# Two expert layers: 128 tokens apart in both, activations stationary against V, gates stored by groups of four tiles

## What was changed

In both layers 128 tokens stand apart and 384 go through TensorE. In `sums_of` the activations become the stationary operand, one block of 128 tokens at a time, and half a V tile of 512 columns moves: 3 blocks, 3 products and 2 halves are 18 matmuls to a tile, where there were 24. The sum comes out with tokens on partitions and is added to X from PSUM; the copies and transposes at the end are gone, and so are the spreading and folding of the two halves in layer 0. The gate matrix lies in memory as (group of four tiles, partition, 32-token chunk, 4 x 32): a load is one run per partition, and a store is 32 runs of 512 bytes per partition. The tile `other` gives way to a tile `pad` that nothing uses.

```diff
-APART = [P // 2, P]
+APART = P
...
-    T0 = FEW = APART[l]
-    halves = P // FEW
+    T0 = APART
     N = T - T0
-    NBT, NH = N // BT, N // HT
-    HS = SLOTS // halves
+    NBT, NH, NB = N // BT, N // HT, N // P
     NG, VR = 3, 3
-    JOIN0 = 10 if halves > 1 else 6
+    JOIN0 = 6
...
-        rows_here = lambda c: 32 * (sum(len(range(c % NG, SLOTS * few // P, NG)) for few in APART[0:l]) + c // NG + 1)
+        rows_here = lambda c: 32 * (l * len(range(c % NG, SLOTS, NG)) + c // NG + 1)
         joins = {}
-        for c in range(HS):
-            joins.setdefault(JOIN0 + (c * 7 // 4 if halves > 1 else c * 15 // 16), []).append(c)
+        for c in range(SLOTS):
+            joins.setdefault(JOIN0 + c * 15 // 16, []).append(c)
         fw = lambda t: t[:].rearrange("p k e -> p (k e)")
         dot_bank = lambda n: psum[:, n % 2, :]
         list_bank = lambda tb: psum[:, 6 + tb % 2, :]
+        sum_bank = lambda b, half: psum[:, 2 + 2 * b + half, :]
...
                 def store_gates(c):
                     sp.wait_ge(s["gate_copied"], 2 * c + 2)
-                    sp.dma_start(tile_at(gates_dram, c), held[c % 2][:].rearrange("p i t -> p (i t)")).then_inc(gate_out[c % 2], 16)
+                    sp.dma_start(gates_dram[:, :, c, :].rearrange("g p x -> p g x"),
+                                 held[c % 2][:].rearrange("p (g r) t -> p g (r t)", r=GE)).then_inc(gate_out[c % 2], 16)
...
-                        sp.dma_start(gate[g % 2][:].rearrange("p c r t -> p c (r t)"),
-                                     gates_dram.rearrange("c p (i t) -> p c i t", t=HT)[:, 0:NH, g * GE:(g + 1) * GE, :].rearrange("p c i t -> p c (i t)")
-                                     ).then_inc(g_in[g % 2], 16)
+                        sp.dma_start(gate[g % 2][:].rearrange("p c r t -> p (c r t)"),
+                                     gates_dram[g][:, 0:NH, :].rearrange("p c x -> p (c x)")).then_inc(g_in[g % 2], 16)
...
-                if halves > 1:
-                    sp.wait_ge(s["joined"], HS)
-                    sp.dma_start(other[0:FEW], acc[FEW:]).then_inc(s["folded"], 16)
...
-                    for k in range(KD):
-                        k = (k + 2) % KD if n == 0 else k
-                        if n == 0 and k == 0:
-                            pe.wait_ge(s["gelu_done"], PK)
-                        for x, (w, q) in enumerate([(vh, al), (vl, ah), (vh, ah)]):
-                            mm = nc.tensor.matmul(psum[:, k, 0:N], w[p][:, k * P:(k + 1) * P], q[p][:], start=(n == 0 and x == 0), stop=(n == PK - 1 and x == 2))
+                    for b in range(NB):
+                        for x, (w, q) in enumerate([(vh, ah), (vl, ah), (vh, al)]):
+                            for half in range(2):
+                                mm = nc.tensor.matmul(sum_bank(b, half), q[p][:, b * P:(b + 1) * P], w[p][:, half * W:(half + 1) * W],
+                                                      start=(n == 0 and x == 0), stop=(n == PK - 1 and x == 2))
                         if n == PK - 1:
-                            mm.then_inc(s["bank_done"], 1)
+                            mm.then_inc(s["block_done"], 1)
                     if n < PK - 1:
                         mm.then_inc(s["y_mm"], 1)
...
-                for half in range(2):
-                    pe.wait_ge(s["y_copied"], 2 * half + 2)
-                    pe.wait_ge(s["y_copied_v"], 2 * half + 2)
-                    for b in range(TB):
-                        for k in range(4):
-                            mm = nc.tensor.transpose(psum[:, 4 * half + b, k * P:(k + 1) * P], ys[half][:, k, b * P:(b + 1) * P], m.ident[:])
-                        mm.then_inc(s["y_turned"], 1)
...
-                for k in range(0, KD, 2):
-                    a.wait_ge(s["bank_done"], k + 1)
-                    a.copy(ys[k // 4][:, k % 4, T0:], psum[:, k, 0:N]).then_inc(s["y_copied"], 1)
...
-                for half in range(2):
-                    v.memset(ys[half][:, :, 0:T0], 0.0).then_inc(s["few_in"], 1)
-                v.wait_ge(s["joined"], HS)
-                if halves > 1:
-                    v.wait_ge(s["folded"], 16)
-                for i, x in enumerate((acc, other)[0:halves]):
-                    v.tensor_tensor(m.X[0:FEW, 0, :], m.X[0:FEW, 0, :], x[0:FEW], ALU.add).then_inc(s["few_in"], 1)
-                    v.wait_ge(s["few_in"], i + 3)
-                for k in range(1, KD, 2):
-                    v.wait_ge(s["bank_done"], k + 1)
-                    v.tensor_copy(ys[k // 4][:, k % 4, T0:], psum[:, k, 0:N]).then_inc(s["y_copied_v"], 1)
-                for half in range(2):
-                    for b in range(TB):
-                        v.wait_ge(s["y_turned"], TB * half + b + 1)
-                        x = m.X[:, b, half * W:(half + 1) * W]
-                        v.tensor_tensor(x, psum[:, 4 * half + b, :], x, ALU.add).then_inc(s["x_added"], 1)
+                v.wait_ge(s["joined"], SLOTS)
+                v.tensor_tensor(m.X[:, 0, :], m.X[:, 0, :], acc[:], ALU.add).then_inc(s["x_added"], 1)
+                for b in range(NB):
+                    v.wait_ge(s["block_done"], b + 1)
+                    for half in range(2):
+                        x = m.X[:, b + 1, half * W:(half + 1) * W]
+                        v.tensor_tensor(x, sum_bank(b, half), x, ALU.add).then_inc(s["x_added"], 1)
 
 
 def final_stage(nc, m, io):
...
-    m.gates_dram = nc.dram_tensor("gates_by_token", (T // 32, P, P * 32), F32, kind="Internal").ap()
+    m.gates_dram = nc.dram_tensor("gates_by_group", (PK // GE, P, T // 32, GE * 32), F32, kind="Internal").ap()
```

More of the change, by code:

```diff
@@ L1692, in experts_stage @@
                                    "gate_out0", "gate_out1", "v_in0", "v_in1", "v_in2", "g_in0", "g_in1", "d_in0", "d_in1", "v_hi", "v_lo", "gated",
-                                   "act_hi", "act_lo", "y_mm", "bank_done", "x_added",
-                                   "picked", "spread", "weighed_few", "joined", "few_in", "folded", "y_copied", "y_copied_v", "y_turned", *TableWork.SEMS) as s:
+                                   "act_hi", "act_lo", "y_mm", "block_done", "x_added",
+                                   "picked", "weighed_few", "joined", *TableWork.SEMS) as s:
         sb = lambda n, sh, dt=F32: ctx.enter_context(buffer(nc, n, sh, dt))
@@ L1708, in experts_stage @@
             own = tmp("own", [P, P])
-            ids_b = tmp("ids_b", [P, 2, HS], U32)
-            w_b = tmp("w_b", [P, HS])
             iota = tmp("iota", [P, P])
@@ L1737, in experts_stage @@
         acc = sb("acc", [P, D])
-        other = sb("other", [P, D])
-        ys = [x[:].rearrange("p a b c -> p (a b c)").rearrange("p (k t) -> p k t", k=4) for x in scratch]
+        pad = sb("pad", [P, D])
         vv = [sb(f"v{i}", [P, D]) for i in range(VR)]
@@ L1800, in _ @@
                         store_gates(c)
[L1801 to L1804, removed]
                     if n == V0:
@@ L1846, in _ @@
                 pool.wait_ge(s["picked"], 1)
-                if halves > 1:
-                    pool.wait_ge(s["spread"], 32)
                 pool.wait_ge(s["dot_mm"], PK)
@@ L2065, in pick_few @@
                     o3 = out3[0]
[L2066 to L2073, removed]
+                    st.link(v.scalar_tensor_tensor(flat[:], o3[:, 0, :], float(P), o3[:, 1, :], ALU.mult, ALU.add))
+                    st.then(v.tensor_scalar(pick[:, 0, :], flat[:], float(row0 * P), None, ALU.add))
+                    st.then(v.tensor_scalar(pick[:, 1, :], flat[:], float(T), token[:], ALU.mult, ALU.add))
+                    st.then(v.tensor_copy(pick_w[:], o3[:, 2, :]))
                     st.settle()
@@ L2077, in join @@
                 def join(c):
-                    if c == 0 and halves > 1:
-                        v.wait_ge(s["spread"], 32)
                     v.wait_ge(m.rows_picked[c % NG], rows_here(c))
```

## What the kernel has to compute

```python
u = u_tab[ii]
act = jax.nn.gelu(jnp.einsum('bthkd,btd->bthk', u, hh).astype(F32)) * gg
vv = v_tab[ii]
return jnp.einsum('bthk,bthkd->btd', act.astype(h.dtype), vv)
```

## Baseline

| | |
|---|---|
| median of 3 runs | 4990.21 us (4982.97 to 5015.07) |
| span of the profiled execution | 4991.8 us |
| TensorE matmul busy | 4595.1 us, 92% |
| VectorE busy | 2772.5 us, 56% |
| ScalarE busy | 1725.3 us, 35% |
| matmuls of V (`sums_of`), three groups of 2048 recorded each | 721.4, 719.3 and 719.3 us |
| gate loads from memory, each 896 KB by the page | 32 listed |

### One profiled run, no edit

The page is one execution under the profiler, slowest core; times in us unless marked ns, Lnnn a source line. Parts: engine busy times, 40 slices in busy tenths (PEclk is TensorE's granted clock), DMA queues, the critical chain, the costliest instruction groups (busy, mean ns, idle before and its releaser), DMA issues. The chain is left out here.

```text
span 4991.8 us, 57557 instructions
## 1 busy us (share of the span) xinstructions
PE 4595.1 (92%) x23016; PEld 3903.8 (78%) x23016; DVE 2772.5 (56%) x4603; ACT 1725.3 (35%) x2143; POOL 649.4 (13%) x460
## 2 busy tenths in 40 slices
PE   5699788879999999999999997898999999999998
PEld 4577666657888888898997775675778888899998
DVE  6422545337975542688663226353589554258887
ACT  3323223233335552332333232223333455233333
POOL 0000210000210000122210003000012000035553
PEclk9899889999999999999999998898999999999999
DMA  4322124212445565787873221312224455479997
GB/s 178 146 96 110 47 73 141 101 44 76 142 143 196 203 211 184 244 270 243 272 250 116 87 106 70 93 68 85 89 94 145 167 204 204 154 269 336 339 333 261
DMA packets 341656, 822.34 MB, mean 165 GB/s; under 512 B 28496, under 2 KB 197200, under 8 KB 322704
## 3 DMA queue, kind: packets, MB, share of 16 engines
q1 hardware_dynamic: 307600, 717.89, 42.1%
q0 software_dynamic: 33792, 100.79, 5.6%
HBM read 658.36 MB, written 155.71 MB: 163 GB/s over the span
## 5 line engine op out<-in xcount | busy, mean ns | idle before, releaser
L1903 PE MATMUL psum<-al,vh 128*128 128x448 f32 (+1 forms) x2048 | 721.4, 352 | 33.3 <-DVE al L2124 29.6
L1903 PE MATMUL psum<-ah,vh 128*128 128x448 f32 (+1 forms) x2048 | 719.3, 351 | 0.0
L1903 PE MATMUL psum<-ah,vl 128*128 128x448 f32 (+1 forms) x2048 | 719.3, 351 | 0.0
L2010 DVE TENSOR_TENSOR ul<-u,uh 128x1024 fp32r<-128x1024 f32 x256 | 365.1, 1427 | 625.0 <-ACT uh L1935 622.6
L306 DVE TENSOR_TENSOR w_lo<-w,w_hi 128x1024 fp32r<-128x1024 f32 x200 | 244.2, 1224 | 729.1 <-ACT w_hi L301 727.9
L1869 PE MATMUL psum<-h_lo,uh 128*128 128x512 f32 x2048 | 517.1, 395 | 15.0 <-DVE ul L2010 15.0
L1966 ACT CAST vh<-v 128x1024 fp32r<-128x1024 f32 x256 | 269.2, 1051 | 710.6 <-PE psum L1903 608.5
L1869 PE MATMUL psum<-h_hi,ul 128*128 128x512 f32 x2048 | 508.1, 390 | 0.0
L1869 PE MATMUL psum<-h_hi,uh 128*128 128x512 f32 x2048 | 505.8, 389 | 0.0
L2122 DVE TENSOR_TENSOR vl<-v,vh 128x1024 fp32r<-128x1024 f32 x256 | 313.4, 1224 | 266.0 <-ACT vh L1966 254.1
L1869 PEld LDWEIGHTS psum<-h_lo,uh 128*128 128x128 f32 x2048 | 381.4, 189 | 94.3 <-DVE ul L2010 17.4
(11 more groups left out here) (430 smaller groups left out, 6865.1 us busy)
## 6 DMA issues: line engine op xcount, KB each, us to landing
u<-in_peer_u SPq DMA_DIRECT2D x256, 512.0 KB, 3.8
v<-in_peer_v SPq DMA_DIRECT2D x256, 512.0 KB
gelu_of_dots<-ge SPq DMA_DIRECT2D x256, 256.0 KB, 2.1
gates_by_token<-held SPq DMA_DIRECT2D x26, 2048.0 KB, 7.5
act<-gelu_of_dots SPq DMA_DIRECT2D x32, 896.0 KB
gate<-gates_by_token SPq DMA_DIRECT2D x32, 896.0 KB
w<-in_w_fm SPq DMA_DIRECT2D x12, 2048.0 KB, 8.0
w<-in_w_gate SPq DMA_DIRECT2D x12, 2048.0 KB, 7.9
```

The costliest lines, as they stand in the source:

```text
L1903: mm = nc.tensor.matmul(psum[:, k, 0:N], w[p][:, k * P:(k + 1) * P], q[p][:], start=(n == 0 and x == 0), stop=(n == PK - 1 and x == 2))
L2010: v.tensor_tensor(fw(ul[r]), u[r][:], fw(uh[r]).bitcast(F32), ALU.subtract).then_inc(s["u_lo"], 1)
```

## Expected

TensorE was taken to pace layer 0's V stage before, VectorE (tables) and transfers after, full DMA engines layer 1's. Gains of 5 + 35 + 14 + 7, about 61 us, gave 4930 us, range 4890 to 4970.

## Timing with the edit

New time over old: 0.9881, so faster.

The changed kernel took 4928.61 us, the median of 4 runs (4923.12 to 4943.19), beside 4988.2 us for the kernel before. The ratio is 0.9881, with a 95% interval of 0.9862 to 0.9899: 59.6 us, or 1.2%, faster. The profiled execution has a span of 4941.3 us.

A forecast was written before the change was run, and what follows sets the result against it.

The forecast's parts named there:

- The floor of TensorE: V stages: 18 matmuls of 512 columns at 227 ns take 4.09 us a tile, 0.76 us less than before in layer 0.
- Layer 0 can't collect what TensorE saves: Layer 0's V stage: not 97 us but 35 us less, about 600 us; gathers double, about 4.4 us a tile is the floor.
- VectorE's pace at the tables: Layer 0's V stage, some 50 tiles where VectorE makes tables: 4.8 to 4.9 us a tile after, 4.85 before at 86% busy.
- the stage's time: Layer 0's V stage before the change: 24 matmuls of 202 ns, 4.85 us a tile, some 635 us.
- The estimate for the other tiles: Layer 0's V stage outside the tables: 78 tiles at 4.4 us, plus 15 us for storing tables at a full DMA.
- Layer 1's V stage: About 567 us before; gains only 5 us, as the bytes stay the same and the DMA engines stay full.
- The ends of the stages: Copies, transposes and adds behind the last matmul shrink by about 7 us in each layer.
- The U stages: Layer 0's U stage: four fewer batches of gate products, each near 1.9 us of a full TensorE, give 7 us.
- The danger that the prediction named: Both U stages: 512-byte gate stores hold up U's tiles; 24 stores at 5 us eat 120 us, kernel near 5050 us.

## Review

### Why the prediction was right in its time, and where a step was wrong

**The time.** 4930 us was predicted, 4928.61 us measured. The gain was forecast as 61 us and came to 59.6. It has no single source. The kernel before took 4988.2 us. With 64 more tokens apart in layer 0 and nothing else, it took 4968.0 us; with the moving V and the direct addition to X as well, 4946.3 us; with the new gate layout on top, 4928.6 us. By these medians the three steps are worth 20, 22 and 18 us; in the changed stages of single traces they are worth 28.7, 13.1 and 18.6 us. The interval of each median's ratio is 7 to 9 us to either side, so the cause is threefold, about a third each, and which part is the largest is not shown. The first: TensorE does 384 columns for each tile of V in layer 0 where it did 448, and four batches of gate products fewer in the U stage. The second: the ends of the stages are 8.1 us shorter, and layer 0's V stage 7.3 us. The third: the gate loads of layer 1, in longer runs, need less time of DMA engines that are full.

**The floor of TensorE, right.** The prediction took 18 matmuls of 512 columns as 4.09 us a tile. With nearly all gathers of V's rows left out, layer 1's V stage ran at 522.8 / 128 = 4.08 us. The section "Back-to-back issue gap" of the Trainium skill's page "TensorE: Matmul & The Clock Gate" gives columns / 2.4 + 2.5 ns for an isolated matmul, which is 216 ns for 512 columns; the traces here show 227 ns in streams of these, and 172 ns for 384 columns, so the step between the two agrees (55 ns for 128 columns, 53 by the formula), and each matmul has about 10 ns more. The lower sustained figure that this page of the Trainium skill gives for 512 columns, 131 ns, isn't met in any stage here.

**Layer 0 can't collect what TensorE saves, right.** Of the 97 us that 0.76 us a tile would be, the V stage gained 27.0 us (639.8 to 612.8). The prediction had 35. It named two limits, VectorE where it makes the next layer's tables and the transfers elsewhere, and both are shown. With the gathers left out, a tile took 5.03 us in the tables' stretch (5.15 with them) and 4.09 us behind it (4.56 with them). With the joins cut to 32 columns, it took 4.49 us in the tables' stretch and 4.52 us behind it. Waiting also costs TensorE more than the wait. Its matmuls of layer 0's V stage stood idle for 62.6 us, and kept it busy for 550.2 us at a mean granted clock of 0.97; as many matmuls kept it busy for 522.4 us at a clock of 1.00 in layer 1 with the gathers left out:

```profile
1977.00:2590.00 613.00, 550.15 (x2305) 438.44 (x2303) 513.78 (x757) 197.62 (x262) 304.54 (x256) 0.97 0.85 311
```

How much of these 28 us is the clock's share, no run shows by itself.

**VectorE's pace at the tables, the step that was wrong in layer 0.** The prediction read 4.85 us a tile before, with VectorE 86% busy, and put 4.8 to 4.9 us after. But 4.85 us is the pace of other stretches. In the window that it quoted, 2200 to 2300 us, TensorE did 457 matmuls, 19.0 tiles of 24, which is 5.25 us a tile; over the 250 us of tables it was 5.08 us. In the first 100 of these TensorE was still 100% busy (496 matmuls, 4.84 us a tile); in the other 150, with VectorE 88% busy, a tile took 5.25 us (686 matmuls) and TensorE stood idle 6.2 us for VectorE's low parts. So VectorE already held TensorE up in part of the stretch. The same slip is in the stage's time: 128 tiles at 4.85 us are 621 us and not the 635 that the prediction gave, and 639.8 were measured.

After the change a tile took 5.15 us, with VectorE 95% busy. Its work rose from 4.35 us a tile (213.8 us for 49.2 tiles) to 4.88 us (236.5 us for 48.5), as the joins brought more than the narrower gate work gave back. In these 250 us 52 joins took 66.8 us where 28 took 36.0, which is 0.65 us a tile more (the prediction put 0.55); the two gate operations gave back 0.14 us a tile. The work lies within the 4.8 to 4.9 us of the prediction, the time of a tile does not, and the prediction set the two equal. This is 49 tiles at 0.3 us, about 15 us, and explains why the stage took 612.8 us where about 600 were predicted. Measured as a gain the miss is only 8 us, since the stage before was also put 5 us too short. The estimate for the other tiles, (78 x 4.4 + 15) / 78 = 4.59 us, was met with 4.56.

**Layer 1's V stage, wrong by its size and its reason.** 5 us were predicted, because the bytes stay the same and the DMA engines stay full; 13.5 us came. The bytes did stay the same (182.18 MB), but not the time that they need. The gate loads are now single runs of 6 KB per partition where they were 12 runs of 512 bytes. The hardware queue's 114.57 MB took 315.8 us of all DMA engines where they took 339.5. With the old layout put back alone, the stage returned from 550.1 to 563.7 us, against 563.6 before: so the layout made all of this gain and the new form of the matmuls none of it, within the 2 us by which this stage varies. The queue of the gathers took 179.6 and 178.2 us, the same. In the Trainium skill's page "DMA: Bandwidth & Descriptors", the specifications put the line rate at 512 bytes and more, and the section "Why small descriptors are slow (HBM only)" tells of a fixed overhead of some 3 cycles in each packet beside one cycle for 32 bytes, which would be 19 cycles for 16 at 512 bytes, 19% more (an estimate from that page of the Trainium skill). Here the 25 MB of gates cost 23.7 us of all engines more in short runs; at the rate of the whole queue after (114.57 MB in 315.8 us) they would take about 69 us, so the excess is about a third. The direction agrees, the measured size is larger, and the measurement decides: runs of 512 bytes did not reach the rate of longer ones here.

**The ends of the stages, too large.** 7 us were predicted for each layer, 4.1 us came: 5.8 us from the last matmul to the last addition before, 1.7 us after. Most copies before had already run under the last matmuls, and the transposes under the additions: in layer 0 the first of eight additions began 0.9 us after the last matmul had, and all eight took 4.9 us. Of the six additions after, only the last ones lie behind the last matmul.

**The U stages.** Four fewer batches of gate products were put at 7 us, and gave 9.4 us with the tokens apart alone and 10.9 us in all. The danger that the prediction named, that stores in runs of 512 bytes hold up the tiles of U (5 us for each of 24 stores, a price that came from no trace), did not show: a store of 2 MB took 9.8 us to land and not 7.6, the DMA share in the stage rose from 0.58 to 0.67, and with the old stores the U stages took 748.6 and 749.9 us against 747.6 and 748.3.

**How the misses cancelled.** Against the sum, layer 0's V stage gave 8 us less and the ends 5.8 us less, and layer 1's V stage gave 8.5 us more and the U stages 4.7 us more (60.4 us in the stages for 61 predicted). The total was closer than its terms.

### What to carry to other kernels

Before work is moved from one engine to others, count the tiles done in a stretch, not only the busy shares: an engine that is 86 to 88% busy can already hold up another, as VectorE did where a tile took 5.25 us here and not 4.84. And an engine's work for a tile (4.88 us) is not yet the time of a tile (5.15 us). Where the DMA engines are full, the length of the runs counts beside the bytes: put the short runs into the stage where the DMA engines have time to spare (58% busy, no cost seen) and the long ones into the stage where they are full (99%, 13.6 us gained). Fewer and wider matmuls over the same columns gave 7.3 us in layer 0's V stage; in layer 1, where TensorE waited for others, they gave none but the shorter end.

### What was not expected of the hardware

Runs of 512 bytes read from memory cost about a third more DMA time (23.7 us more of all 16 engines for 25 MB) than the same bytes in runs of 6 KB, if these go at the mean rate of their queue. And joins on VectorE cost time in layer 1 although it was only 81% busy there (447.6 us of 550.1): with them cut to 32 columns, the stage fell from 550.1 to 531.0 us, and the idle time of TensorE's matmuls before the activations' low parts from 20.4 us to 6.2 us. But VectorE's work alone doesn't hold TensorE up: with the rows gathered for three joins only and every join whole, VectorE did the same work (446.8 us) in 522.8 us, 85% busy, and TensorE stood idle 0.4 us. So in this stage the joins cost time only together with the gathers. In the kernel after VectorE waited 37.4 us (29 times) for gathered rows before a join, and ScalarE 38.0 us for tiles of V; which of these two late transfers matters was not tested. The granted clock was 1.00 in this stage in all three kernels.
